# Both FFNs' down projections by seven block products in two of three slices, with five ring places and the down stage begun while the last pair is open

## The chip, the cores and the metric

The kernel runs on the 8 cores of one Trainium2 chip. Each core computes 1024 of the 8192 positions; nothing is exchanged between cores, as each also computes what it needs of the 32 positions ahead of its own (the halo). The metric is device time in microseconds (us) of the slowest core. A granted clock of 1.00 in the profile is TensorE's full speed.

## The reference, cut to what matters

```python
h = h + 0.5 * swiglu(rmsnorm(h, ffn1_norm), ffn1_w_gate, ffn1_w_up, ffn1_w_down)
# ... the mixers: one input projection, gated spatial mixing, a convolution, two projections
h = h + m @ w_out
h = h + 0.5 * swiglu(rmsnorm(h, ffn2_norm), ffn2_w_gate, ffn2_w_up, ffn2_w_down)
g = sigmoid(rmsnorm(h, ple_norm) @ w_ple_gate)
h = h + g * (p @ w_ple_proj)
out = rmsnorm(h, final_norm)

def swiglu(x, w_gate, w_up, w_down):
    return (silu(x @ w_gate) * (x @ w_up)) @ w_down
```

The width of h is 2048, that of an FFN 5632. Weights are float32 in memory and bfloat16 on TensorE.

## The kernel before, in words

**Layout.** Activations lie transposed: channels on the 128 partitions, positions along the free axis. A core's 1024 positions are two halves, A and B, of 512 columns. In FFN 1 the first 16 columns of each half are computed with the halo instead, so a large matmul has 496 columns there and 512 in FFN 2; the halo products have 64 columns. A matmul instruction multiplies a 128x128 weight block by one 128-row chunk of such columns, and sums into one of 8 PSUM banks.

**Slices.** The 44 chunks of 128 FFN channels are made in three slices of 16, 16 and 12 chunks (`SLICES`, line 28). A slice has a gate and up stage, which fills G (`gbufs`: k chunks by A and B, bfloat16), and a down stage, which multiplies G by `w_down` and adds half of the result to h. The residual h does not fit beside G and the inputs in slices 0 and 1; it is kept in DRAM (`hsp`) and passes through SBUF in windows of two 128-channel chunks (1 MB for A and B together).

**Seven products.** The gate and up stages work on pairs j (two FFN chunks; one 256-column tile of gate weights and one of up weights). The first 3 pairs of FFN 1 and the first 2 of FFN 2 (`LEAD`) are made plainly. From then on `strassen` (line 553 on PE) treats the weight tile as 2x2 blocks and the input as 2x2 blocks, and makes seven products of eight matmuls for gate and for up in the order 4, 3, 2, 5, 1, 6, 7 (`PRODUCTS`), where the plain form would need eight. The factors are sums of weight blocks (DVE, `w_sum`, line 1184: three of them, for 1, 6 and 7, into buffers of their own, `slots_of`; those of 2 and 5 in place in the ring) and sums of input blocks, made once. DVE combines the products in PSUM and in `tmp`; ACT copies product 4 and applies silu.

**Down stages.** `down_units` gives the order: eight rounds q, each with one 256-column tile of `w_down`, for A, for the halo (FFN 1) and for B. A round has 2 x 2 x 16 large matmuls into banks taken in turn, each bank read by one DVE operation that adds 0.5 of it to the window (lines 1333 to 1362). PE waits ahead of the first of them for the last block of G (line 627). Slice 2 has 12 chunks; its residual is loaded whole (`resident`).

**Queues.** Every weight tile (read as float32, 2 MB; written as bfloat16, 1 MB) is issued from POOL's queue in the order of `weight_order` into a ring of `NS` = 6 places: tile t goes to place t mod 6 once tile t-6 is free (line 1747), and DVE and PE wait on that place's semaphore. Where a pair's product 5 is done its tile is free; in a down round all uses of the tile must be done. SP's queue carries the windows (`windows`, line 1786): three places, each out as two transfers of 512 KB, then a wait for their landing, then two transfers in. Everything on a queue or an engine runs in the order written.

## Time and profile before

| | us |
|---|---|
| median of 3 runs (3018.7 to 3039.99) | 3021.1 |
| the profiled execution | 3019.74 |
| its span, slowest core (others 3013.6 to 3017.3) | 3018.2 |
| PE busy | 2944.5 |
| DVE busy | 1664.9 |
| ACT busy | 459.7 |
| POOL busy | 362.2 |

The profile is of one execution, on the slowest core. Busy time is a sum over stages with different limits, so a share of the whole span does not say what a stage waits for. FFN 1 runs from the start to about 950 us: its pair stages end at 267, 586 and 855 us, each followed by a down stage. FFN 2 runs from about 2016 to 2872 us, with pair stages that end at 2218, 2525 and 2782. Matmuls overlap, so the mean length of one (354 to 379 ns in the groups) is longer than the step from one to the next; the length of an uninterrupted piece of the chain over its count gives the step.

### The profile page before, as it was taken

How to read it: one execution, taken by the hardware profiler on the slowest of the kernel's cores; microseconds unless marked ns; L12 is line 12 of the kernel's file. 1: busy time of each engine (PE TensorE's matmuls, PEld its weight loads, DVE VectorE, ACT ScalarE, POOL GpSimd, SP SyncE). 2: the span in 40 equal slices, each digit the busy share in tenths (PEclk: the TensorE clock that was granted, in tenths of full speed). 3: DMA queues.
4: the chain of work that ended last, by engine and by line, in shares of the span. 5: the costliest groups of instructions: out<-in, count | busy, mean ns of one | idle time of the engine just before them, and what ended most of it. 6: DMA issues, size and time to landing. Idle time of an engine off the chain costs nothing.

```text
span 3018.2 us, 47930 instructions; the slowest of 8 cores (3013.6 to 3018.2 us)
## 1 busy us (share of the span) xinstructions
PE 2944.5 (98%) x18009; PEld 1401.5 (46%) x18009; DVE 1664.9 (55%) x2551; ACT 459.7 (15%) x781; POOL 362.2 (12%) x453
## 2 busy tenths in 40 slices
PE   5999999999999999999999999999999999999997
PEld 2544555455544544444444444444444444444445
DVE  2474256525646977742788752256632663265467
ACT  2110011100112121030012030121100110011233
POOL 0000000000022031110032110220000000000430
PEclk9999999999999999999999999999999999999999
DMA  8654864476477677888769889866558645855733
GB/s 193 129 95 92 212 144 85 84 200 142 81 213 163 119 135 145 149 148 152 139 117 164 151 165 195 187 140 128 92 117 222 127 84 120 203 111 122 147 61 112
DMA packets 81121, 421.29 MB, mean 140 GB/s; under 512 B 10368, under 2 KB 14720, under 8 KB 41856
## 3 DMA queue, kind: packets, MB, share of 16 engines
q0 software_dynamic: 40880, 291.26, 55.7%
q1 hardware_dynamic: 40016, 126.97, 12.2%
q8 instruction: 149, 2.44, 0.3%
q14 instruction: 76, 0.62, 0.1%
HBM read 650.72 MB, written 58.72 MB: 235 GB/s over the span
## 4 chain that ended last, share of the span: by engine, by line
PE 93%; DVE 3%; DMA 2%; issue 1%; ACT 0%; SPq 0%; POOL 0%; DVEq 0%; POOLq 0%; ACTq 0%
PE ps L507 54%; PE ps L577 30%; PE ps L700 7%; DMA low<-xT 1%; PE ps L669 1%; DMA ring<-f1g 1%; DVE low L1120 0%; DVE h L1120 0%; DVE h L1602 0%; PE ps L748 0%; DVE rs L1607 0%; PE ps L513 0%; DVE h L1362 0%; DVE rs L1115 0%; ACT sq L861 0%
## 5 line engine op out<-in xcount | busy, mean ns | idle before, releaser
L507 PE MATMUL ps<-low,ring 128*128 128x512 bf16 (+2 forms) x5440 | 1053.8, 354 | 5.8 <-DVE low L1293 5.7
L507 PEld LDWEIGHTS ps<-low,ring 128*128 128x128 bf16 x5440 | 481.3, 98 | 549.5 <-issue 17.5
L507 PE MATMUL ps<-h,ring 128*128 128x512 bf16 (+2 forms) x2432 | 509.6, 370 | 21.2 <-DVE h L1120 9.2
L507 PEld LDWEIGHTS ps<-h,ring 128*128 128x128 bf16 x2432 | 238.9, 98 | 284.8 <-issue 32.6
L1444 DVE SCALAR_TENSOR_TENSOR h<-low,dww_sb,h 128x512 f32<-128x512 bf16 x480 | 361.9, 819 | 0.0
L577 PE MATMUL ps<-low,ring 128*128 128x512 bf16 x1280 | 279.5, 379 | 0.9 <-DVE h L1362 0.9
L577 PE MATMUL ps<-h,ring 128*128 128x496 bf16 x1216 | 260.1, 372 | 0.0
L577 PEld LDWEIGHTS ps<-low,ring 128*128 128x128 bf16 x1280 | 125.2, 98 | 152.2 <-issue 1.4
L1362 DVE SCALAR_TENSOR_TENSOR low<-ps,low 128x496 f32<-128x496 f32 (+1 forms) x96 | 65.1, 679 | 218.3 <-PE ps L507 218.3
L1362 DVE SCALAR_TENSOR_TENSOR h<-ps,h 128x512 f32<-128x512 f32 (+1 forms) x96 | 65.6, 684 | 216.9 <-PE ps L507 216.6
L577 PEld LDWEIGHTS ps<-h,ring 128*128 128x128 bf16 x1216 | 117.7, 98 | 131.2
L1674 POOL TENSOR_TENSOR rs<-rs,sq 128x512 f32<-128x512 f32 x105 | 127.0, 1210 | 201.8 <-ACT sq L861 196.3
L1237 DVE TENSOR_TENSOR tmp<-tmp,ps 128x512 f32<-128x512 f32 (+1 forms) x78 | 53.0, 679 | 147.9 <-PE ps L577 147.9
L1752 POOL DMA_DIRECT2D ring<-win x96 | 51.8, 541 | 537.4 <-PE ps L507 391.9
L507 PE MATMUL ps<-ring,low 128*128 128x512 bf16 x512 | 113.6, 379 | 0.0
L700 PE MATMUL ps<-h,ring 128*128 128x512 bf16 x512 | 113.1, 379 | 0.0
L700 PE MATMUL ps<-low,ring 128*128 128x512 bf16 x512 | 112.8, 379 | 0.0
L1519 DVE TENSOR_TENSOR tmp<-tmp,ps 128x512 f32<-128x512 f32 x32 | 22.0, 687 | 160.7 <-PE ps L700 160.7
L909 ACT ACTIVATE tmp<-ps 128x512 f32<-128x512 f32 (+1 forms) x78 | 46.0, 591 | 341.8 <-PE ps L577 336.7
L1247 DVE TENSOR_TENSOR tmp<-tmp,ps 128x512 f32<-128x512 f32 (+1 forms) x78 | 53.0, 680 | 69.5 <-ACT tmd L915 53.7
L1018 ACT ACTIVATE tmp<-ps 128x512 f32<-128x512 f32 x64 | 37.8, 597 | 325.9 <-PE ps L507 325.8
L700 PEld LDWEIGHTS ps<-h,ring 128*128 128x128 bf16 x512 | 50.1, 98 | 61.1 <-issue 1.1
(172 smaller groups left out, 2653.9 us busy)
## 6 DMA issues: line engine op xcount, KB each, us to landing
ring<-win POOLq DMA_DIRECT2D x96, 1024.0 KB, 10.1
ring<-f1g POOLq DMA_DIRECT2D x22, 1024.0 KB, 10.8
ring<-f1u POOLq DMA_DIRECT2D x22, 1024.0 KB, 14.6
ring<-f2g POOLq DMA_DIRECT2D x22, 1024.0 KB, 10.4
ring<-f2u POOLq DMA_DIRECT2D x22, 1024.0 KB, 13.3
ring<-f1d POOLq DMA_DIRECT2D x16, 1024.0 KB, 12.0
hsp<-low SPq DMA_DIRECT2D x32, 512.0 KB, 11.9
h<-hsp SPq DMA_DIRECT2D x16, 1024.0 KB, 17.3
```

The lines of the kernel that those rows point to most:

```text
L507: ins = e.matmul(out, lhs(k), rhs(k), start=(first and k == 0), stop=(k == nk - 1), skip_group_check=True)
L577: ins = e.matmul(ps[:, b, lo:], w[:, k, :], xo[:, k, lo:], start=(k == 0 and m in (4, 3, 1, 6)), stop=(k == 7), skip_group_check=True)
L669: ins = e.matmul(ps[j * CR:(j + 1) * CR, CONV_BANKS[i], :], dg[p][rows, d, k, :], z_view(p, c)[rows, 2 + k:2 + k + TN], start=(k == 0), st ...
L700: ins = e.matmul(ps[:, b, :], wt[:, k, l * 128:(l + 1) * 128], src[:, k, :], start=(k == 0), stop=(k == NDC - 1), skip_group_check=True)
L909: e.activation(tP[g][:, lo:], ps[:, g, lo:], AF.Copy).then_inc(s4_ok, ev(s4_ok, (s, j, g)))
L1018: e.activation(tmp[:, i, :], ps[:, banks.where[use], :], AF.Sigmoid).then_inc(gate_ok, ev(gate_ok, use, [("bank", use)]))
L1237: e.tensor_tensor(tP[g][:, lo:], tP[g][:, lo:], ps[:, 2 + g, lo:], ALU.add).then_inc(st_ok, ev(st_ok, (s, j, "r", g)))
L1247: e.tensor_tensor(tQ[g][:, lo:], tP[g][:, lo:], ps[:, g, lo:], ALU.subtract).then_inc(st_ok, ev(st_ok, (s, j, "q", g)))
L1362: e.scalar_tensor_tensor(hd[:, x, c0 + l, lo:], ps[:, banks.where[use], lo:], 0.5, hd[:, x, c0 + l, lo:], ALU.mult, ALU.add).then_inc(h_ok ...
L1444: ins = e.scalar_tensor_tensor(R1[:, c, :], z[:, 2 + k:2 + k + TN], dww[:, c, k:k + 1], R1[:, c, :], ALU.mult, ALU.add)
L1674: e.tensor_tensor(rs[:, x, :], rs[:, x, :], sq[:, sqs.where.get((s, x, dc), 0), :], ALU.add).then_inc(sum_ok, ev(sum_ok, (s, x, dc), [("sq ...
L1752: e.dma_start(out=ring[:, t % NS, 0:nk_of(t) * 256], in_=wd[name][j]).then_inc(w_ld[t % NS], 16)
```

## The change

In slices 0 and 1 of both FFNs the down projection is made as the gate and up projections are: the tile of `w_down` is 2x2 blocks (8 k-chunks by 128 columns each), G is 2x2 blocks (8 k-chunks by A or B), and a round has seven products of eight matmuls, in the order 2, 5, 1, 4, 3, 7, 6, into banks 0 to 3 in even rounds and 4 to 7 in odd ones. Slice 2 keeps its plain form.

- **Weight sums** per round: five, as in a pair for one tile, made by DVE during the round before. Their buffers are eight (`wx`): four in `Cc` and four in the sixth ring place.
- **Ring.** FFN tiles use five places; other stages six. `place`, `turn` and `before` replace the division by `NS`. POOL's sums for the norms are tied to the tile that has been freed, as before. The sixth place is filled again behind the last product 7 of each FFN.
- **Sums of G** (`g_sum`): products 1, 3, 4, 6 and 7 need sums or differences of G blocks. They are made two chunks at a time, during the last three pairs, and the last two chunks behind the last G block.
- **PE** waits for parts of G at k = 0 and k = 6 of each product of round 0 only. The next round's halo product stands behind product 5.
- **ACT** copies product 2 of each round (`down_copy`): one `activation` with `Copy` from bank 0 or 4 to `tmp`, behind product 2 and behind the last use of that part of `tmp` two rounds before.
- **DVE** in a round: four combinations (r, q, q1, p), six additions to the window (two of them from `tmp`), the five sums for the next round; in round 7 the eight sums of the next pair instead. Within a pair the weight sums move: those for 5 are made in the pair itself, those for 7 at its end.
- **Windows.** Two places; each window is four pieces of 256 KB (half and chunk), which go out in two groups (A1 and B0; A0 and B1), each group followed by a wait for its landing and by the transfers in for the window after next.
- **Slice 2**: the wait for the last G block moves from the first to the eleventh matmul.

```diff
+    place, turn, before = [], [], []
+    at_slot, seen, held_by = -1, [0] * NS, [None] * NS
+    for key in order:
+        few = key[0][:2] in ("f1", "f2")
+        at_slot = (at_slot + 1) % NS
+        if few and at_slot == NS - 1:
+            at_slot = 0
+        if not place:
+            at_slot = NS - 1
+        seen[at_slot] += 1
+        place.append(at_slot)
+        turn.append(seen[at_slot])
+        before.append(held_by[at_slot])
+        held_by[at_slot] = len(place) - 1
+    def sum_slot(key, m):
+        if key[0] == "p":
+            return {6: key[2] % 2 * 2, 1: 4, 7: 6}[m] + key[3]
+        return {7: 0, 6: 1, 1: 4}[m] + key[2] % 2 * (1 if m == 1 else 2)
...
+        def down_h(s, i, q):
+            t, wt = weight((s, "d", i, q))
+            nk = SLICES[i][1] - SLICES[i][0]
+            if q == 0:
+                e.wait_ge(g_ok, at(g_ok, (s, H, SLICES[i][1] // 2 - 1)))
+            use = (s, "dh", i, q)
+            if i == 2:
+                b = bank(use)
+            else:
+                b = 4 * (q % 2) + 3 if q else 6
+                bank_at(b, use)
+            for l in range(2):
+                ins = mms(ps[:, b, l * HW:(l + 1) * HW], lambda k: wt[:, k, l * 128:(l + 1) * 128],
+                          lambda k: gh[:, k, :], nk, l == 0)
+            ins.then_inc(mm_ok, ev(mm_ok, use, [("w", t)] if i == 2 else ()))
+        def down_strassen(s, i, q):
+            lo = HE if s == "f1" else 0
+            n = 8 * i + q
+            t, _ = weight((s, "d", i, q))
+            f0 = SLICES[i][0]
+            for m, b in ((2, 0), (5, 1), (1, 2), (4, 0), (3, 1), (7, 3), (6, 2)):
+                b += 4 * (q % 2)
+                use = (s, "D", m, n)
+                if m in (2, 5, 1, 7):
+                    bank_at(b, use)
+                if m == 4:
+                    e.wait_ge(s4_ok, at(s4_ok, (s, "D", n)))
+                if m == 3:
+                    e.wait_ge(st_ok, at(st_ok, (s, "D", n, "r")))
+                if m == 6:
+                    e.wait_ge(st_ok, at(st_ok, (s, "D", n, "q1")))
+                if m not in (4, 3):
+                    e.wait_ge(ws_ok, at(ws_ok, ("d", s, n, m)))
+                w = weights_of(("d", s, n), m, t)
+                go = gop(s, m)
+                for k in range(8):
+                    if q == 0 and k in (0, 6):
+                        if m == 2:
+                            e.wait_ge(g_ok, at(g_ok, (s, A, f0 + 6)))
+                        elif m == 5:
+                            e.wait_ge(g_ok, at(g_ok, (s, B, f0 + (15 if k else 13))))
+                        else:
+                            e.wait_ge(gs_ok, at(gs_ok, (s, i, m, 3 if k else 2)))
+                    ins = e.matmul(ps[:, b, lo:], w[:, k, :], go[:, k, lo:], start=(k == 0 and m in (2, 5, 1, 7)),
+                                   stop=(k == 7), skip_group_check=True)
+                ins.then_inc(mm_ok, ev(mm_ok, use, [("w", t)] if m == 3 else
+                                       [("wsum", ("d", s, n, m))] if m in (1, 6, 7) else ()))
+                if m == 5 and s == "f1":
+                    if q < 7:
+                        down_h(s, i, q + 1)
+                    else:
+                        glu_h(s, pairs(s, i + 1)[0])
...
+                        for k in range(nk):
+                            if q == 0 and l == 0 and k == 0:
+                                e.wait_ge(g_ok, at(g_ok, (s, A, f1 - 4)))
+                            if q == 0 and l == 0 and k == nk - 2:
+                                e.wait_ge(g_ok, at(g_ok, (s, A, f1 - 2)))
+                            ins = e.matmul(ps[:, b, lo:], wt[:, k, l * 128:(l + 1) * 128], gbuf[:, k, x, lo:],
+                                           start=(k == 0), stop=(k == nk - 1), skip_group_check=True)
...
+        def g_sum(s, i, m, kp):
+            ks = slice(2 * kp, 2 * kp + 2)
+            g = gbufs[s]
+            lo = HE if s == "f1" else 0
+            g11, g12 = g[:, 2 * kp:2 * kp + 2, A, lo:], g[:, 2 * kp:2 * kp + 2, B, lo:]
+            g21, g22 = g[:, 8 + 2 * kp:10 + 2 * kp, A, lo:], g[:, 8 + 2 * kp:10 + 2 * kp, B, lo:]
+            f = SLICES[i][0] + 8 + 2 * kp
+            if m in (1, 3, 6):
+                e.wait_ge(g_ok, at(g_ok, (s, B, f + 1)))
+            if m in (4, 7):
+                e.wait_ge(g_ok, at(g_ok, (s, A, f)))
+            out = gop(s, m)[:, ks, lo:]
+            if s == "f2" and i == 0 and m == 4 and kp == 0:
+                for quad in range(3):
+                    e.wait_ge(h_sp[B][quad], 32)
+            if m == 4:
+                ins = e.tensor_tensor(out, g21, g11, ALU.subtract)
+            if m == 3:
+                ins = e.tensor_tensor(out, g12, g22, ALU.subtract)
+            if m == 1:
+                ins = e.tensor_tensor(out, g11, g22, ALU.add)
+            if m == 6:
+                ins = e.tensor_tensor(out, g12, g11, ALU.add)
+            if m == 7:
+                ins = e.tensor_tensor(out, g21, g22, ALU.add)
+            ins.then_inc(gs_ok, ev(gs_ok, (s, i, m, kp)))
...
+                if j > LEAD[s]:
+                    w_sum(("p", s, j, g), 5)
+            following(6)
...
+            earlier_g(4)
+            earlier_g(3)
...
+            following(1)
+            earlier_g(1)
+            if down:
+                w_sum(("d", s, 8 * i), 7)
+                w_sum(("d", s, 8 * i), 6)
...
+            earlier_g(6)
+            earlier_g(7)
+            if down:
+                w_sum(("d", s, 8 * i), 2)
+                w_sum(("d", s, 8 * i), 5)
+                w_sum(("d", s, 8 * i), 1)
...
+                g_sum(s, i, 1, 3)
...
+                g_sum(s, i, 4, 3)
+                g_sum(s, i, 3, 3)
+                g_sum(s, i, 7, 3)
+                g_sum(s, i, 6, 3)
+            following(7)
...
+            P, Q = tP[u], tQ[u]
+            w = win(s, u)
+            def following(m):
+                if q < 7:
+                    w_sum(("d", s, n + 1), m)
+            def next_pair(m, g):
+                w_sum(("p", s, pairs(s, i + 1)[0], g), m)
+            def residual(x, l, src):
+                return e.scalar_tensor_tensor(w[:, x, l, lo:], src, 0.5, w[:, x, l, lo:], ALU.mult, ALU.add)
+            def arrived(x, l):
+                v = hw_in[4 * u + 2 * x + l]
+                e.wait_ge(v, 16 * at(v, (s, n, x, l)))
+            if s == "f1":
+                for x in (A, B):
+                    for l in range(2):
+                        arrived(x, l)
+                halo_down(s, i, q, w, 0)
+            e.wait_ge(mm_ok, at(mm_ok, (s, "D", 5, n)))
+            e.wait_ge(s4_ok, at(s4_ok, (s, "D", n)))
+            e.tensor_tensor(P[:, lo:], P[:, lo:], ps[:, b + 1, lo:], ALU.add).then_inc(
+                st_ok, ev(st_ok, (s, "D", n, "r")))
+            following(7)
+            if q == 7:
+                next_pair(7, 0)
+                next_pair(7, 1)
+            e.wait_ge(mm_ok, at(mm_ok, (s, "D", 4, n)))
+            e.wait_ge(st_ok, at(st_ok, (s, "D", n, "r")))
+            e.tensor_tensor(Q[:, lo:], ps[:, b, lo:], P[:, lo:], ALU.subtract).then_inc(
+                st_ok, ev(st_ok, (s, "D", n, "q")))
+            arrived(A, 1)
+            residual(A, 1, ps[:, b, lo:]).then_inc(h_ok, ev(h_ok, (s, i, A, 2 * q + 1), [("bank", (s, "D", 2, n))]))
+            e.wait_ge(st_ok, at(st_ok, (s, "D", n, "q")))
+            e.tensor_tensor(Q[:, lo:], Q[:, lo:], ps[:, b + 2, lo:], ALU.add).then_inc(
+                st_ok, ev(st_ok, (s, "D", n, "q1")))
+            following(6)
+            if q == 7:
+                next_pair(6, 0)
+                next_pair(6, 1)
+            e.wait_ge(mm_ok, at(mm_ok, (s, "D", 3, n)))
+            e.tensor_tensor(P[:, lo:], ps[:, b + 1, lo:], P[:, lo:], ALU.subtract).then_inc(
+                st_ok, ev(st_ok, (s, "D", n, "p")))
+            arrived(B, 0)
+            residual(B, 0, ps[:, b + 1, lo:]).then_inc(h_ok, ev(h_ok, (s, i, B, 2 * q), [("bank", (s, "D", 5, n))]))
+            arrived(A, 0)
+            e.wait_ge(st_ok, at(st_ok, (s, "D", n, "q1")))
+            residual(A, 0, Q[:, lo:]).then_inc(st_ok, ev(st_ok, (s, "D", n, "h11")))
+            following(2)
+            following(5)
+            if q == 7:
+                next_pair(1, 0)
+                next_pair(2, 0)
+            e.wait_ge(mm_ok, at(mm_ok, (s, "D", 7, n)))
+            e.wait_ge(st_ok, at(st_ok, (s, "D", n, "h11")))
+            residual(A, 0, ps[:, b + 3, lo:]).then_inc(h_ok, ev(h_ok, (s, i, A, 2 * q), [("bank", (s, "D", 7, n))]))
+            arrived(B, 1)
+            e.wait_ge(st_ok, at(st_ok, (s, "D", n, "p")))
+            residual(B, 1, P[:, lo:]).then_inc(
+                st_ok, ev(st_ok, (s, "D", n, "h22"), [("tmp", (s, "DP", n)), ("tmp", (s, "DQ", n))]))
+            following(1)
+            if q == 7:
+                next_pair(2, 1)
+            e.wait_ge(mm_ok, at(mm_ok, (s, "D", 6, n)))
+            e.wait_ge(st_ok, at(st_ok, (s, "D", n, "h22")))
+            residual(B, 1, ps[:, b + 2, lo:]).then_inc(
+                h_ok, ev(h_ok, (s, i, B, 2 * q + 1), [("bank", (s, "D", 1, n))]))
+            if q == 7:
+                next_pair(1, 1)
...
+        def win_in(s, n, x, l):
+            q, v = n % 8, hw_in[4 * (n % 2) + 2 * x + l]
+            of = xTv[:, 2 * q + l, x * TN:x * TN + TN] if s == "f1" and n < 8 else hspv[:, x, 2 * q + l, :]
+            e.dma_start(out=win(s, n % 2)[:, x, l, :], in_=of).then_inc(v, 16 * ev(v, (s, n, x, l)))
+        def win_out(s, n, x, l):
+            i, q, v = n // 8, n % 8, hw_out[4 * (n % 2) + 2 * x + l]
+            e.wait_ge(h_ok, at(h_ok, (s, i, x, 2 * q + l)))
             if s == "f1":
                 e.wait_ge(hh_ok, at(hh_ok, (s, i, q)))
-            for x in range(2):
-                e.dma_start(out=hspv[:, x, 2 * q:2 * q + 2, :], in_=wins[s][:, n % 3, x, :, :]).then_inc(
-                    hw_out[n % 3], 16 * ev(hw_out[n % 3], (s, n, x)))
+            e.dma_start(out=hspv[:, x, 2 * q + l, :], in_=win(s, n % 2)[:, x, l, :]).then_inc(
+                v, 16 * ev(v, (s, n)))
         def windows(s):
             e.wait_ge(xn_ok, at(xn_ok, (s, B, NDC - 1)))
-            for n in range(3):
-                win_in(s, n)
+            for n in range(2):
+                for x, l in ((A, 1), (B, 0), (A, 0), (B, 1)):
+                    win_in(s, n, x, l)
             for n in range(16):
-                win_out(s, n)
-                e.wait_ge(hw_out[n % 3], 16 * at(hw_out[n % 3], (s, n, B)))
-                if n + 3 < 16:
-                    win_in(s, n + 3)
+                for two in (((A, 1), (B, 0)), ((A, 0), (B, 1))):
+                    for x, l in two:
+                        win_out(s, n, x, l)
+                    for x, l in two:
+                        v = hw_out[4 * (n % 2) + 2 * x + l]
+                        e.wait_ge(v, 16 * at(v, (s, n)))
+                        if n + 2 < 16:
+                            win_in(s, n + 2, x, l)
```

In the diff's DVE part `residual` adds 0.5 of a product or of a combination to the window, `arrived` waits for a piece of it, and `following` and `next_pair` make weight sums.

## Rows read from the trace of the kernel before

**Rows 1.** The page: busy time by engine, the chain by engine, one group (section 5).

```profile
PE 2944.5 (98%) x18009; PEld 1401.5 (46%) x18009; DVE 1664.9 (55%) x2551; ACT 459.7 (15%) x781; POOL 362.2 (12%) x453
...
PE 93%; DVE 3%; DMA 2%; issue 1%; ACT 0%; SPq 0%; POOL 0%; DVEq 0%; POOLq 0%; ACTq 0%
...
L1444 DVE SCALAR_TENSOR_TENSOR h<-low,dww_sb,h 128x512 f32<-128x512 bf16 x480 | 361.9, 819 | 0.0
```

**Rows 2.** Busy time by windows: start:end and length, engines, clock, DMA share, GB/s.

```profile
269.00:386.00 117.00, 116.73 (x834) 59.65 (x835) 28.47 (x62) 0.05 (x1) 4.23 (x8) 1.00 0.73 183
386.00:588.00 202.00, 200.33 (x1344) 100.44 (x1341) 128.78 (x210) 30.74 (x56) 8.45 (x16) 1.00 0.55 103
```

**Rows 3.** The chain of waits in order: start us, length us, what.

```profile
176.60 23.43 PE ps L577 x112
...
269.27 116.59 PE ps L507 x832
...
2093.06 124.49 PE ps L577 x576
2219.45 110.68 PE ps L507 x512
2331.06 193.56 PE ps L577 x896
```

**Rows 4.** Groups by form, 269 to 386 us: busy, mean ns, idle before.

```profile
L507 PE MATMUL ps<-low,ring 128*128 128x496 bf16 x512 | 108.6, 372 | 1.9 <-DVE low L1293 1.9
```

**Rows 5.** Timeline, 2300 to 2382 us: start, length, instruction, idle before it.

```profile
2330.22 0.69 DVE L1362 SCALAR_TENSOR_TENSOR h<-ps,h 128x512 f32<-128x512 f32 x1 [2.76 <-PE ps L507]
...
2331.06 13.97 PE L577 MATMUL ps<-low,ring 128*128 128x512 bf16 x64 [0.94 <-DVE h L1362]
...
2360.75 0.69 DVE L1237 TENSOR_TENSOR tmp<-tmp,ps 128x512 f32<-128x512 f32 x1 [3.70 <-PE ps L577]
...
2366.53 0.68 DVE L1251 TENSOR_TENSOR h<-tmd,ps 128x512 bf16<-128x512 f32 x1
2367.13 1.29 DVE L1200 TENSOR_TENSOR Cc<-ring 128x1024 bf16<-128x1024 bf16 x2
```

**Rows 6.** All DMA issues: KB of one transfer, median us to landing.

```profile
ring<-f1g POOLq DMA_DIRECT2D x22, 1024.0 KB, 10.8
ring<-f1u POOLq DMA_DIRECT2D x22, 1024.0 KB, 14.6
...
hsp<-low SPq DMA_DIRECT2D x32, 512.0 KB, 11.9
...
oT<-h SPq DMA_DIRECT2D x16, 256.0 KB, 2.4
```

**Rows 7.** Timeline of POOL near FFN 1's first pair.

```profile
140.25 0.53 POOL L1752 DMA_DIRECT2D ring<-f1g  x1 [14.20 <-PE ps L507]
```

**Rows 8.** Timeline of PE in FFN 1's first pair.

```profile
148.10 2.03 PE L507 MATMUL ps<-xnh,ring 128*128 128x64 bf16 x64
...
164.53 3.51 PE L577 MATMUL ps<-h,Cc 128*128 128x496 bf16 x16 [1.02 <-DVE tmp L1270]
```

**Rows 9.** DMA issues from 920 to 960 us.

```profile
ring<-win POOLq DMA_DIRECT2D x5, 1024.0 KB, 19.1
```

**Rows 10.** The DMA issue at 297.25 us.

```profile
low<-xT SPq DMA_DIRECT2D x1, 512.0 KB, 5.4
```

**Rows 11.** Busy time by windows, after the issues of 284.7 and of 298.6.

```profile
287.00:290.00 3.00, 3.00 (x16) 1.40 (x15) 0.67 (x1) 0.00 (x0) 0.00 (x0) 1.00 0.84 139
293.00:296.00 3.00, 3.00 (x16) 1.37 (x14) 0.68 (x1) 0.00 (x0) 0.00 (x0) 1.00 0.82 284
299.00:314.00 15.00, 15.00 (x101) 7.54 (x100) 3.12 (x7) 0.00 (x0) 0.67 (x2) 1.00 0.78 210
```

**Rows 12.** DMA queues from 269 to 386 us: packets, MB, share of 16 engines.

```profile
q0 software_dynamic: 1061, 7.64, 40.8%
q1 hardware_dynamic: 5024, 13.63, 31.9%
```

More of the change, by code:

```diff
@@ L946, in ffn @@
                     strassen(s, j, j + 1 if halo and j < js[-1] else None)
+                if i < 2:
+                    for q in range(8):
+                        down_copy(s, i, q)
+                        if halo and q == 7:
+                            silu_h(s, pairs(s, i + 1)[0])
             for x, q in down_units(2, halo):
@@ L1228, in strassen, with earlier_g @@
             f = 2 * j
-            def following(m, g):
-                if nj is not None:
-                    w_sum(s, nj, m, g)
+            js = pairs(s, i)
+            last = j == js[-1]
+            down = last and i < 2
+            jl = j - SLICES[i][0] // 2
+            kp = jl - 5 if i < 2 and jl >= 5 else None
+            def following(m):
+                if not last:
+                    for g in range(2):
+                        w_sum(("p", s, j + 1, g), m)
+            def earlier_g(m):
+                if kp is not None:
+                    g_sum(s, i, m, kp)
             for g in range(2):
@@ L1342, in ffn @@
+                    strassen(s, i, j, j + 1 if halo and j < js[-1] else None)
+                if i < 2:
+                    for q in range(8):
+                        down_strassen(s, i, q)
+                    continue
+                for x, q in down_units(i, halo):
+                    hd, c0 = hs[nxt][:, :, :, :], 2 * q
+                    if x != H and q % 2 == 0:
+                        e.wait_ge(h_ld[x][q // 2], 16 if halo else 48)
                     if x == H:
[L1343 removed]
```

325 lines of the change are left out of this document (171 added, 154 removed).

## The prediction, on record before the changed kernel ran

> **What bounds the kernel now.** I began with the page: PE is busy for 98% of the span, and the chain that ended last is 93% PE [rows 1]. The matmul is the path; what shortens PE's instruction stream shortens the kernel, unless a new wait takes its place. The table by stages then shows the reserve of the others [rows 2]: in a pair stage of the gate and up projections DVE is busy for 129 of 202 us, in a down stage for 28 of 117. There DMA is the fuller resource, 0.73 against 0.55. So the change takes PE work out of the stages where DVE has most room and DMA least.
>
> **Unit costs.** In FFN 2 896 matmuls of 512 columns take 193.56 us without a gap: 0.216 us each, 1.728 for a product of eight; in FFN 1 112 of 496 columns take 23.43: 0.209 and 1.673 [rows 3]. One slice's down stage of FFN 1 takes 116.59 us, 512 of its 832 matmuls are large (107.1) [rows 4], the other 320 small ones of the halo; 32 of the small belong to each round, (116.59-107.1)/10 = 0.95 us. DVE issues one 512-element operation per 0.60 us, a sum over a weight tile too (two take 1.29) [rows 5]. Its operation starts 0.32 us behind the product that it reads: the third product of the pair that starts at 2331.06+24.20 ends at 2360.44, and the add starts at 2360.75. From DVE's end to PE's start it is 0.15 (2330.91 to 2331.06); I take 0.2.
>
> **1. Matmuls removed: -54.5 us.** A round (one 256-column down tile) has 4 x 16 = 64 large matmuls before and 7 x 8 = 56 after. Sixteen rounds of FFN 1 by 1.673 are 26.8 us, sixteen of FFN 2 by 1.728 are 27.7.
>
> **2. Stage edges: -12.4 us, and 1 comes back.** Before, the down stage waits for the last gate product: PE's idle time is 1.9 us in FFN 1 [rows 4], and from 2217.55 to 2219.45 in FFN 2 [rows 3]. There are six such edges, 11.5 us in all. At 2331.06 PE also waited 0.94 for a bank [rows 5]. After, the first down product reads a finished half of G, so in slices 0 and 1 what is needed next is the sums over the last quarter of G. I put them in order from the last pair's end T, FFN 2: DVE comes to the add behind product 7 at T+0.3 (eight sums of 0.60 are queued ahead of it, behind products 1 and 6), writes the last G block to T+3.5, and ends the last sum at T+6.0. PE meanwhile does products 2, 5, 1 and 4 (to T+6.9); the fifth needs DVE's first add, T+6.0+0.7+0.2 = T+6.9. It meets to a few tenths; I take 0.25 for each of four edges, 1 us, bounds 0 and 6 (1.5 each, two DVE sums and a hand-over more). In slice 2 ten matmuls (2.1 us) run ahead of the wait of 1.9, so that is covered.
>
> **3. The loop through DVE in a round: +7 us.** After the fourth product (4) ends, DVE does seven operations before the weight sum that the next round's first product waits for: q, residual, q1, weight sum, p, residual, residual. FFN 2: 4 x 1.728 + 0.32 + 7 x 0.60 + 0.68 + 0.2 = 12.3 us against PE's 7 x 1.728 = 12.1. FFN 1: 4 x 1.673 + 0.95 + 0.32 + 7 x 0.59 + 0.67 + 0.2 = 13.0 against 12.66. That is 0.25 us in 28 of 32 rounds (the last of a slice has no follower): 7 us. The bounds are 0 (the hand-overs overlap) and 14 (a residual with both inputs in SBUF has no row of its own; the three-input form that reads SBUF alone takes 0.82 instead of 0.69 [rows 1, 5], and I allow that twice on the way). DVE's total, 16 or 17 operations in 12.3 us, is 85% and fits. The eight sums of the next pair in round 7 take the place of five and end before that pair's third product. ACT's one copy a round (0.60) is free under products 5 and 1; without that cover it would stand in front of the fourth.
>
> **4. Five places: +1.8 us.** A tile of up weights is now issued when the gate tile one pair earlier frees, and PE's halo matmuls need it 18 us later (25.3 a pair, less 13.9, plus 6.7); such tiles land in 10.8 and 14.6 us [rows 6], so this is hidden in the steady pairs. It is not in FFN 1's first pair. Tile u4 moves to the issue at 140.25 [rows 7]; the first of two tiles lands in 10.8, at 151, and PE asks for it at 148.1 [rows 8]: +2.8. The sums of that pair for product 1 now lie behind q1, which takes away the 1.02 us that product 7 waited. Net 1.8; bounds -1.0 and +6 (a landing of 15). In FFN 2's first pair no halo asks, and DVE has time to spare. The weight queue of POOL is passed by one place everywhere; at the ends of the FFNs the first tile of the next stage is issued about 23 us before its use, where tiles land in a median of 19.1 [rows 9], so I cost that at nothing; without that margin each us more would show.
>
> **5. Residual windows: +7 us.** Two windows in four pieces of 256 KB take the place of three. SP now waits for two landings of outgoing pieces in series in a round, and the window of round n must go out and come in before round n+2. In FFN 1 the halo's residual wants all four pieces at its round's start. Piece B0 is written 11.7 us after its round began; SP sends A0 and B1 only when it has landed; then those must land and come in: 11.7+3h against two rounds and 3.3, 29.1. In FFN 2 the last pieces are wanted at 24.6+10.9 = 35.5. What is h, the way of a piece? From below 2.4 us (256 KB to oT), from above 11.9 (512 KB out [rows 6]). A 512 KB piece that met an idle queue landed in 5.4 [rows 10]. I take it between 5 and 7 us: from 0 to 3.6 us late in each of the six pairs of rounds of FFN 1 that wait for a window on its second use, 1.2 in the mean, none in FFN 2: 7 us. The ends: 0 for h up to 5.8, and 167 for 11.5 (rival B).
>
> What shares the way: after an issue of both at 284.7, DMA moves 139 GB/s at 0.84 busy, about a weight tile's own rate (1.05 MB in some 6.3 us), and six us later 284 at 0.82 [rows 11]. The outgoing window hardly moves while the tile does. The packet times agree: q0's 1061 packets take 0.408 of 16 engines' 117 us, 0.72 each; q1's 5024 take 0.12 [rows 12]. A turn of both is 0.8 us, a piece has 8 packets of 2 KB an engine, so it needs 0.7 us alone and 6.5 beside a tile. The Trainium skill ("DMA: Bandwidth & Descriptors", Queues, rings and completion order) says each DMA engine takes turns between its queues packet by packet; the trace agrees. By that rule smaller pieces don't pass a tile sooner; were each of the three legs caught in full beside one, h would be near 8.5 with the fixed part, and the whole gain gone. Only one or two of three can be caught, as a tile is in flight 7 of 12.6 us.
>
> **Sum.** -54.5-12.4+1+7+1.8+7 = -50.1 us. The profiled execution took 3019.7 (span 3018.2); less 50.1 it is 2969.6. The median of the three runs shown is 1.4 higher: I forecast 2971 us.
>
> **Rivals.** **A, DMA's throughput becomes the round.** A round's traffic (a tile, a window in, one out) keeps DMA busy for 0.78 of 15 us, 11.7 us [rows 11]; before, a round was (107.1+7.6)/8 = 14.3. If a round cannot go below 13.7, the 32 are longer by 1.05 and 1.6, 42 us, in which the loop of step 3 is hidden, so 3021-54.5-12.4+1+1.8+42 = 2999. For: DMA would be at 0.9. Against: tiles may lag, with some 42 us from a tile's issue to its first use in the down stage (four rounds less the eight us between product 3 and product 5). The Trainium skill ("HBM Reference") gives a core of a streaming pair about 358 GB/s; by it the 4.2 MB of a round would take an estimated 11.7 us, under the round, so it speaks for the forecast. **B, the windows' way back sets the pace: slower.** With h = 11.5 each pair of rounds is late by 11.7+34.5-29.1 = 17 in FFN 1 and 10.7 in FFN 2, three times in each of four slices: 167 us, and the total 3131. It decides from h = 5.8; at 8.5 it eats the gain. For: the order of SP's waits and [rows 11]; against: [rows 10] and the 2.4. **C, the tile for the halo is late in every pair**, should it take 19 us as tiles at the first projection do [rows 9]: 1 us in FFN 1's 19 pairs, 2990. Against: there other traffic runs. **D, nothing stalls at all**: steps 3 and 5 and the new edges at zero: 3021-54.5-12.4+1.8 = 2956. **E, the change does not do what it says** (the products are issued as before): 3021; the diff replaces the matmul loop, so hardly.
>
> **Chances.** Forecast, 2960 to 2995: 0.62. D 0.12, A 0.10, C 0.03, B 0.11 (0.04 of it a partial B between 2991 and 3051), E 0.02. The range that leaves out at most two in ten is 2950 to 3000. About 1% (30 us) can be told from no change in a measurement of this kernel. Faster than 2991: forecast and D whole, a share of A and C: 0.80. Within 1%: most of A and C, E and partial B: 0.12. Slower: 0.08.
>
> **What would show it.** The down stage of FFN 2 at about 99 us for 448 matmuls (12.1 to 12.6 a round), of FFN 1 at 104 to 107; no wait of 1.9 us ahead of them; DVE at 85% there. Step 3 is wrong if PE waits for nothing at a round's start or for over 0.5; step 5 if DVE waits for DMA longer than 2 us in FFN 1 or at all in FFN 2; A if DMA stands at 0.95 and PE waits for ring tiles; step 4 if PE's halo products wait for ring in pairs beyond the first. A granted clock below 1.00 [rows 2] in the down stages would upset all of it.

## The result and the profile after

The changed kernel took 3048.0 us in the median of 16 runs (the fastest 3040.6), the kernel before 3020.1 beside it. In some runs the chip holds the cores of one die at a lower clock and the time is longer: these are left out of every ratio and of every median below (3044.8 and 3019.1 us here). The ratio is 1.0101, with a 95% interval of 1.0078 to 1.0124. The change is slower by 1.0%, where I had forecast 2971 us and 1.7% faster.

The page of the kernel after, its slowest core: engines, chain, the down products' groups, and the outgoing window pieces (median us to landing last).

```profile
span 3039.1 us, 49467 instructions; the slowest of 8 cores (3029.9 to 3039.1 us)
PE 2909.8 (96%) x17753; PEld 1375.9 (45%) x17753; DVE 1912.6 (63%) x2983; ACT 479.6 (16%) x813; POOL 359.8 (12%) x453
...
PE 76%; DMA 14%; DVE 5%; issue 3%; SPq 1%; ACT 0%; DVEq 0%; POOL 0%; POOLq 0%; ACTq 0%
...
L653 PE MATMUL ps<-low,ring 128*128 128x496 bf16 x640 | 148.1, 385 | 30.0 <-DVE tmp L1499 28.0
L653 PE MATMUL ps<-h,ring 128*128 128x512 bf16 x640 | 147.1, 390 | 27.8 <-DVE ring L1322 26.9
...
hsp<-h SPq DMA_DIRECT2D x64, 256.0 KB, 7.2
hsp<-low SPq DMA_DIRECT2D x64, 256.0 KB, 6.4
```

Against [rows 1], PE is no longer the whole path: 93% of the chain has become 76%, and DMA stands there with 14%. The down products (L653) have 57.8 us of idle time in front of them. The releaser named is DVE, but DVE waits itself, for window pieces. The timeline of PE shows the form of it: first rounds of slice 0 in FFN 1, then later ones (start, length, instruction, idle before it).

```profile
267.76 3.51 PE L653 MATMUL ps<-low,ring 128*128 128x496 bf16 x16
...
280.66 3.51 PE L653 MATMUL ps<-low,ring 128*128 128x496 bf16 x16
...
293.55 3.51 PE L653 MATMUL ps<-low,ring 128*128 128x496 bf16 x16
...
303.18 1.83 PE L653 MATMUL ps<-low,ring 128*128 128x496 bf16 x8 [1.84 <-DVE tmp L1499]
...
319.41 3.25 PE L653 MATMUL ps<-low,ring 128*128 128x496 bf16 x8 [3.15 <-DVE tmp L1499]
...
325.84 3.51 PE L653 MATMUL ps<-low,ring 128*128 128x496 bf16 x16
329.19 1.10 PE L528 MATMUL ps<-low,ring 128*128 128x64 bf16 x32
330.12 3.51 PE L653 MATMUL ps<-low,ring 128*128 128x496 bf16 x16
336.61 3.18 PE L653 MATMUL ps<-low,ring 128*128 128x496 bf16 x8 [2.98 <-DVE tmp L1499]
339.63 3.51 PE L653 MATMUL ps<-low,Cc 128*128 128x496 bf16 x16
342.98 3.51 PE L653 MATMUL ps<-low,ring 128*128 128x496 bf16 x16
...
386.30 1.83 PE L653 MATMUL ps<-low,ring 128*128 128x496 bf16 x8 [0.48 <-DVE tmp L1499]
```

The down stage begins at 267.76 without a wait. The first two rounds take 12.9 us each, a later one 17.1 (325.84 to 342.98). Of the 4.2 us more, 3.0 are the wait, and some 1.3 are the eight matmuls behind it: 3.18 us, where eight took 1.83 in the last round, behind a wait of 0.48.

The chain of waits in the same stretch (start, length, what):

```profile
311.41 8.14 DMA hsp<-h
319.55 0.02 issue
319.56 0.02 SPq L2050
319.58 0.43 issue
320.01 0.33 SPq L2028
...
321.46 7.24 DMA hsp<-h
328.73 0.04 issue
328.76 0.33 SPq L2028
...
329.73 6.87 DMA hsp<-low
336.64 0.04 issue
336.67 0.38 SPq L2028
...
337.68 7.33 DMA hsp<-low
```

From 321.46 on neither DVE nor PE stands in the chain. It is SP's own loop: wait for a landing (about 7.2), issue two pieces in and two out (1.0), wait for the next landing. Two such turns are a round, 321.46 to 337.68 = 16.2 us; PE's waits end 16.2 and 17.2 us apart (303.18, 319.41, 336.61). All four converted down stages, from the start of the first matmul of a product to the start of the last (us):

| stage | after | no outgoing pieces (below) |
|---|---|---|
| FFN 1, slice 0 | 123.3 | 103.8 |
| FFN 1, slice 1 | 120.9 | 104.0 |
| FFN 2, slice 0 | 116.5 | 98.2 |
| FFN 2, slice 1 | 117.7 | 98.2 |

In FFN 2 the same loop shows as a few long waits: the first four rounds live on the windows that are there at the start, then one wait of 8.81 us comes. DVE waits for an incoming piece (first line), PE for DVE (second), and the chain runs from 2241.15 to 2325.35 through SP's turns alone, ten of them, 8.4 us each (third and fourth line, its ends).

```profile
2300.13 0.69 DVE L1486 SCALAR_TENSOR_TENSOR low<-tmp,low 128x512 f32<-128x512 f32 x1 [8.70 <-DMA low<-hsp]
...
2301.57 10.69 PE L653 MATMUL ps<-h,ring 128*128 128x512 bf16 x40 [8.81 <-DVE ring L1322]
...
2241.15 7.60 DMA hsp<-low
...
2325.35 12.79 DMA hsp<-h
```

### The profile page after: what moved, and what is told of

Same layout as the page of the kernel before. It is cut to its first block, busy times and chain, and to the rows that moved or that the text cites. A ratio compares the mean times of both kernels' runs of the same rounds, so it can differ in the third digit from the quotient of the medians.

```text
span 3039.1 us, 49467 instructions; the slowest of 8 cores (3029.9 to 3039.1 us)
## 1 busy us (share of the span) xinstructions
PE 2909.8 (96%) x17753; PEld 1375.9 (45%) x17753; DVE 1912.6 (63%) x2983; ACT 479.6 (16%) x813; POOL 359.8 (12%) x453
## 4 chain that ended last, share of the span: by engine, by line
PE 76%; DMA 14%; DVE 5%; issue 3%; SPq 1%; ACT 0%; DVEq 0%; POOL 0%; POOLq 0%; ACTq 0%
PE ps L528 33%; PE ps L598 29%; PE ps L788 7%; DMA hsp<-h 6%; DMA hsp<-low 5%; PE ps L719 4%; DMA low<-xT 1%; PE ps L757 1%; DMA ring<-f1g 1%; DVE h L1226 1%; DMA h<-hsp 1%; DVE low L1226 1%; SPq L2028 1%; SPq L2035 0%; PE ps L653 0%
## 5 line engine op out<-in xcount | busy, mean ns | idle before, releaser
L528 PE MATMUL ps<-low,ring 128*128 128x512 bf16 (+1 forms) x4032 | 764.8, 348 | 2.8 <-DVE low L1715 2.8
L528 PEld LDWEIGHTS ps<-low,ring 128*128 128x128 bf16 x4032 | 347.5, 98 | 396.4 <-issue 16.2
L598 PE MATMUL ps<-low,ring 128*128 128x512 bf16 x1920 | 419.1, 379 | 2.1 <-DVE ring L1322 1.3
L598 PE MATMUL ps<-h,ring 128*128 128x496 bf16 x1824 | 388.4, 372 | 0.1
L598 PEld LDWEIGHTS ps<-low,ring 128*128 128x128 bf16 x1920 | 187.5, 98 | 230.0 <-issue 4.9
L598 PEld LDWEIGHTS ps<-h,ring 128*128 128x128 bf16 x1824 | 177.0, 98 | 199.4 <-issue 1.3
L528 PE MATMUL ps<-h,ring 128*128 128x496 bf16 (+2 forms) x1024 | 203.5, 354 | 16.0 <-DVE h L1226 9.7
L653 PE MATMUL ps<-low,ring 128*128 128x496 bf16 x640 | 148.1, 385 | 30.0 <-DVE tmp L1499 28.0
L653 PE MATMUL ps<-h,ring 128*128 128x512 bf16 x640 | 147.1, 390 | 27.8 <-DVE ring L1322 26.9
L528 PEld LDWEIGHTS ps<-h,ring 128*128 128x128 bf16 x1024 | 100.7, 99 | 111.3 <-issue 24.2
L1381 DVE TENSOR_TENSOR tmp<-tmp,ps 128x512 f32<-128x512 f32 (+1 forms) x78 | 52.8, 678 | 97.5 <-PE ps L598 97.5
L653 PEld LDWEIGHTS ps<-h,ring 128*128 128x128 bf16 x640 | 63.0, 100 | 111.5 <-issue 43.1
L788 PE MATMUL ps<-h,ring 128*128 128x512 bf16 x512 | 113.1, 379 | 0.0
L788 PE MATMUL ps<-low,ring 128*128 128x512 bf16 x512 | 112.8, 379 | 0.0
L653 PEld LDWEIGHTS ps<-low,ring 128*128 128x128 bf16 x640 | 61.3, 100 | 107.6 <-issue 48.5
L719 PE MATMUL ps<-h,ring 128*128 128x512 bf16 x384 | 83.2, 379 | 0.0
## 6 DMA issues: line engine op xcount, KB each, us to landing
ring<-win POOLq DMA_DIRECT2D x96, 1024.0 KB, 10.4
ring<-f2g POOLq DMA_DIRECT2D x22, 1024.0 KB, 12.1
ring<-f1d POOLq DMA_DIRECT2D x16, 1024.0 KB, 10.4
```

Source lines behind the costliest of these rows:

```text
L528: ins = e.matmul(out, lhs(k), rhs(k), start=(first and k == 0), stop=(k == nk - 1), skip_group_check=True)
L598: ins = e.matmul(ps[:, b, lo:], w[:, k, :], xo[:, k, lo:], start=(k == 0 and m in (4, 3, 1, 6)), stop=(k == 7), skip_group_check=True)
L653: ins = e.matmul(ps[:, b, lo:], w[:, k, :], go[:, k, lo:], start=(k == 0 and m in (2, 5, 1, 7)), stop=(k == 7), skip_group_check=True)
L719: ins = e.matmul(ps[:, b, lo:], wt[:, k, l * 128:(l + 1) * 128], gbuf[:, k, x, lo:], start=(k == 0), stop=(k == nk - 1), skip_group_check= ...
L788: ins = e.matmul(ps[:, b, :], wt[:, k, l * 128:(l + 1) * 128], src[:, k, :], start=(k == 0), stop=(k == NDC - 1), skip_group_check=True)
L1381: e.tensor_tensor(tP[g][:, lo:], tP[g][:, lo:], ps[:, 2 + g, lo:], ALU.add).then_inc(st_ok, ev(st_ok, (s, j, "r", g)))
```

## The experiments

Theory 1: the windows' way out and back, a chain in series through SP with two places, sets the round. Theory 2: DMA's throughput does. Theory 3: the loop through DVE does. Theory 4: five ring places or small pieces do. The texts on record count a round's traffic in DRAM: a weight tile read as float32 (2.1 MB) and a window in and out (1 MB each), 4.2 MB, or 3.1 without the way out. The profile's GB/s count the tile as it is written, in bfloat16 (1 MB), so 3.1 and 2.1 MB.

**All outgoing pieces ahead of the waits.**

```diff
-                for two in (((A, 1), (B, 0)), ((A, 0), (B, 1))):
-                    for x, l in two:
-                        win_out(s, n, x, l)
-                    for x, l in two:
-                        v = hw_out[4 * (n % 2) + 2 * x + l]
+                four = ((A, 1), (B, 0), (A, 0), (B, 1))
+                for x, l in four:
+                    win_out(s, n, x, l)
+                for x, l in four:
+                    v = hw_out[4 * (n % 2) + 2 * x + l]
```

> In each round SP sends all four pieces of the window as they are written and only then waits for the landings, where the changed kernel waits for the first two landings before it sends the last two. Same transfers, same bytes. Theory 1 (the way of a window, out and back in, is a chain of waits in series through SP, and its length sets the round): one of the two outgoing landings leaves the series, so a round of FFN 1 loses up to the 4.2 us by which it now exceeds 12.9 (rounds 4 to 7 of slice 0 took 17.1), and of the some 70 us that the windows cost at least half comes back: 2975 to 3010 us, DMA spans of the window pieces far less in the chain of waits. Theory 2 (DMA throughput of weights and windows together bounds the round): nothing changes, 3035 to 3050. Theory 3 (the DVE loop): nothing changes, 3035 to 3050.

Measured: 2994.5 us, ratio to the kernel before 0.9915 (0.9878 to 0.9952). The four stages took 113.0, 111.3, 109.1 and 101.8 us. No byte less was moved, and 50 us came back (3044.8 to 2994.5). Theory 1 stands; theories 2 and 3, as the cause of the changed kernel's loss, fall. The landings got longer, 10.0 and 8.9 us where they had been 7.2 and 6.4: four pieces are under way together. It is the series that cost, not the single landing.

**The halo's residual later, on top of it.** In DVE's round:

```diff
-            if s == "f1":
-                for x in (A, B):
-                    for l in range(2):
-                        arrived(x, l)
-                halo_down(s, i, q, w, 0)
...
             following(7)
             if q == 7:
                 next_pair(7, 0)
                 next_pair(7, 1)
+            if s == "f1":
+                for x in (A, B):
+                    for l in range(2):
+                        arrived(x, l)
+                halo_down(s, i, q, w, 0)
```

> As the run before, and in FFN 1 the halo's residual, which needs all four pieces of the window, stands behind the sum for product 7 instead of at the round's start: some 4 us more for the last piece. Theory 1: FFN 1's rounds come to 12.9 to 13.1, the total 0 to 20 us below the run before, 2965 to 3000. Theory 2 and 3: as the run before, 3035 to 3050. If FFN 1's rounds get longer than the run before, the halo's later write holds the bank of product 7.

Measured: 2984.7 us, 0.9884 (0.9862 to 0.9907); FFN 1's stages fell to 108.1 and 107.8, 13.5 us a round. FFN 2's, where the edit changes nothing, took 104.5 and 109.9 (109.1 and 101.8 in the run before), so single stages of FFN 2 differ by some 8 us between executions. Within the range of theory 1, though rounds of 12.9 to 13.1 were not reached.

**The halo's residual later, alone.** The same diff of DVE's round, with SP's order of the change.

> The changed kernel with one edit: in FFN 1 the halo's residual, which needs all four pieces, stands behind the sum for product 7 in place of the round's start; SP's order is that of the change. Theory 1: a round is then 14 to 15 in FFN 1 where SP's two landings of some 7 us in series allow no less, and nothing changes in FFN 2: 3025 to 3040. If the pieces' late arrival alone were the cause and not SP's series, FFN 1's whole loss (about 30 us) would come back: 3010 to 3020.

Measured: 3057.1 us in one run, no faster than the changed kernel; FFN 1's stages took 128.4 and 125.6, 16.0 and 15.7 a round. The pieces' due time was moved by 4 us and nothing was gained. I had expected a round of 14 to 15; it is SP's loop of 16 that stayed. PE's waits only changed their name, as its idle time by releaser in L653 shows:

```profile
  DVE ring L1322: 32.4, 11
  DVE hh L1466: 30.8, 11
```

Product 7 now waits for the bank that the halo's residual (L1466) frees. So the due time of a window, on which my step 5 was built, was not what decided, though the new wait for the bank keeps this from being a test of the due time alone.

**The same traffic without the round trip.** Outgoing pieces are read from `rs`.

```diff
-            e.dma_start(out=hspv[:, x, 2 * q + l, :], in_=win(s, n % 2)[:, x, l, :]).then_inc(
+            e.dma_start(out=hspv[:, x, 2 * q + l, :], in_=rs[:, x, :]).then_inc(
...
-                        v = hw_out[4 * (n % 2) + 2 * x + l]
-                        e.wait_ge(v, 16 * at(v, (s, n)))
                         if n + 2 < 16:
                             win_in(s, n + 2, x, l)
+                        if n:
+                            v = hw_out[4 * ((n - 1) % 2) + 2 * x + l]
+                            e.wait_ge(v, 16 * at(v, (s, n - 1)))
...
```

> The outgoing pieces are read from a tile that nobody writes (the norm's scale), so the output is not the reference's, and a new piece comes in as soon as the old one was sent: same transfers, sizes and bytes, but no round trip. Theory 1: the whole window cost goes, 2955 to 2985 us, rounds of 12.9 in FFN 1 and 12.3 in FFN 2. Theory 2 (throughput): the rounds stay at 14.5 to 17, 3025 to 3050. Theory 3 (the DVE loop alone): 3035 to 3050.

Measured: 2978.9 us, 0.9864 (0.9825 to 0.9903). Between theory 1's bounds. SP still waits in each round, for the landings of the round before, and PE still waited up to 5.7 us in FFN 1's slice 1 (a stage of 116.0), so this run has no way out and back for a window, but is not free of waits.

**No outgoing pieces.**

```diff
                     for x, l in two:
-                        win_out(s, n, x, l)
-                    for x, l in two:
-                        v = hw_out[4 * (n % 2) + 2 * x + l]
-                        e.wait_ge(v, 16 * at(v, (s, n)))
+                        i, q = n // 8, n % 8
+                        e.wait_ge(h_ok, at(h_ok, (s, i, x, 2 * q + l)))
+                        if s == "f1":
+                            e.wait_ge(hh_ok, at(hh_ok, (s, i, q)))
                         if n + 2 < 16:
                             win_in(s, n + 2, x, l)
...
```

The last two rounds of each FFN are still sent out, at the end.

> Window pieces only come in (in FFN 1 all from the input), none goes out except those of the last two rounds of each FFN, so the output is not the reference's. Half the window bytes and no round trip. Theory 1: equal to the run before within 10 us, 2955 to 2985. Theory 2: faster than the run before by 20 us or more, since bytes fall from 4.2 to 3.1 MB a round, with the run before above 3010. Theory 3: 3035 to 3050.

Measured: 2963.2 us in one run. That is 16 below the run with all traffic: theory 1 had allowed 10, so the outgoing bytes, or the waits for their landings that the run before kept, still cost something. The granted clock (the column before the DMA share) and GB/s of the two kernels in the same down stages, first the changed kernel:

```profile
269.00:391.00 122.00, 107.52 (x730) 52.11 (x729) 75.91 (x147) 5.58 (x10) 4.22 (x8) 0.94 0.72 175
2230.00:2346.00 116.00, 99.29 (x447) 43.32 (x446) 75.73 (x124) 5.41 (x9) 4.24 (x8) 0.96 0.72 173
```

and without outgoing pieces:

```profile
269.00:373.00 104.00, 103.23 (x738) 51.62 (x736) 78.29 (x151) 5.57 (x10) 4.23 (x8) 1.00 0.62 149
2193.00:2291.00 98.00, 96.84 (x439) 43.01 (x447) 76.63 (x126) 5.41 (x9) 4.23 (x8) 1.00 0.66 158
```

DMA at 0.72 in the slow stages is no full resource. PE, which hardly pauses in the second kernel, keeps its clock at 1.00.

**Half the bytes, the order of the change.** Columns `0:c` of a piece move:

```diff
+            c = TN if n < 2 else TN // 2
...
+            c = TN // 2 if n < 8 else TN
```

The first line is that of the pieces in, the second that of the pieces out.

> The changed kernel with the order of the change, but from the third round on incoming pieces carry half their columns, and outgoing ones too in slice 0 (the output is not the reference's): 128 KB each. If the way of a piece is a fixed round trip, slice 0 of FFN 1 stays at some 123 us and the total at 3035 to 3050. If it goes by bytes, its own or those of the weight tile beside it: landings of 3.5 to 5 us in slice 0, its rounds at 13 to 14 us, and the total 2985 to 3015.

Measured: 3007.6 us in one run; outgoing pieces of 128 KB landed in 4.0 and 4.8 us, slice 0's stages took 110.3 and 110.7. In slice 1, where whole pieces went out (5.9 and 5.2 us), they took 115.9 and 117.6. Two turns of 4.4+1.0 are 10.8 us, below the round of the matmuls; yet slice 0's rounds took 13.8, and in FFN 2 one of the halved pieces landed only after 10.4 us, with a wait of PE of 8.6 behind it. So the middle landing goes largely by bytes, single ones do not, and the series still shows where they are long.

**The kernel before with two window places.** 

```diff
...
-                e.dma_start(out=wins[s][:, n % 3, x, :, :], in_=of).then_inc(
+                e.dma_start(out=wins[s][:, n % 2, x, :, :], in_=of).then_inc(
...
-                if n + 3 < 16:
-                    win_in(s, n + 3)
+                if n + 2 < 16:
+                    win_in(s, n + 2)
```

> The kernel before with two window places in place of three and nothing else changed: matmuls, pieces of 512 KB, the order of SP's waits and the six ring places stay. Theory 1 (two places, with the round trip in series behind the end of a round, set the pace): the window of round n is written at the end of its round of 14.3 us, lands about 12 us later and comes back in 5 to 10, while round n+2 wants it 14.3 us after that end; 3 to 8 us late in up to six of eight rounds of each slice, so 3035 to 3150. Theory 4 (the change's cost lies in the small pieces, in the five ring places or in the sums, not in the number of places): no change, 3015 to 3025.

Measured: ratio 1.0027 (0.9992 to 1.0061), so -2 to +18 us; PE's idle time ahead of the pairs' first products grew from 0.9 to 4.3 us in FFN 2 and from none to 2.7 in FFN 1. The number of places alone does not make the change's 77 us; theory 1's 15 us is at the edge of the interval. SP waits there once in a round, 12.1 us a time in one FFN (193.9 in 16 waits) and 11.4 in the other, under the round of 14.3. It is the change's two groups of pieces, each with a wait of its own, that made two waits of it.

**Outgoing pieces from ACT's queue**, on top of the halo's later place; `act_out` is `win_out` on ACT, and SP keeps the waits and the pieces in.

```diff
                         down_copy(s, i, q)
+                        for x, l in ((A, 1), (B, 0), (A, 0), (B, 1)):
+                            act_out(s, 8 * i + q, x, l)
...
```

> As the run with the halo later (outs first, then landings), but ACT sends the outgoing pieces from its own queue, each behind its copy of the round; SP only waits for landings and brings pieces in. In that run DMA was busy for 0.90 of the 80 us from 300 on and 0.93 of the 40 from 2230 on, where it was 0.77 and 0.65 in the changed kernel. If the rest of the loss (2987 against 2963 with no outgoing pieces) is queueing behind one another in SP's queue: 2965 to 2980. If it is DMA's throughput, or weight tiles now get a smaller share and come late: 2980 to 3000, with DMA at 0.9 still.

Measured: 2991.4 us, 0.9869 (0.976 to 0.998). No better than the same from SP's queue, and DMA is full in FFN 2:

```profile
2230.00:2270.00 40.00, 38.44 (x178) 16.94 (x176) 29.19 (x48) 1.79 (x3) 2.08 (x4) 1.00 0.98 230
2270.00:2340.00 70.00, 67.11 (x310) 29.79 (x309) 50.53 (x81) 6.52 (x11) 2.64 (x5) 1.00 0.99 224
```

Queueing on SP was not the rest of the loss. At 0.98 busy the engines move 230 GB/s, so the 3.1 MB of a round need 13.5 us, an estimate, and more than the round of 12.3.

**Two pieces of 512 KB for a window**, outs first, halo later.

```diff
-            e.dma_start(out=hspv[:, x, 2 * q + l, :], in_=win(s, n % 2)[:, x, l, :]).then_inc(
+            e.dma_start(out=hspv[:, x, 2 * q:2 * q + 2, :], in_=win(s, n % 2)[:, x, :, :]).then_inc(
...
-                for x, l in four:
-                    win_out(s, n, x, l)
+                for x in (A, B):
+                    win_out(s, n, x)
```

> Halo later and all outgoing pieces ahead of the waits, and each window moves in two pieces of 512 KB in place of four of 256 KB (a row of an outgoing piece is then 4 KB and not 2 KB). Same bytes. In the run with four pieces DMA was busy for 0.90 and 0.93 at 230 and 228 GB/s; in the kernel before a window of large pieces moved 284 GB/s at 0.82 [rows 11]. If DMA's throughput on small packets is what is left of the loss (2987 against 2963): 2970 to 2982, with DMA under 0.85 in the down stages. If it is the round trip still: the first piece leaves 4 us later, the same or slower, 2985 to 3005. Both theories: faster than the kernel before.

Measured: 2983.8 us, 0.9871 (0.9851 to 0.9891); stages of 109.5, 108.2, 102.9 and 102.7, DMA 0.94 and 222 GB/s from 2230 to 2270. The same as four pieces within the intervals. The small packets were not what bounds it. This and the run with four pieces are the fastest kernels with the whole computation, both about 1.2% faster than the kernel before.

**One more weight sum in DVE's loop**, on the kernel without outgoing pieces.

```diff
             if m == 6:
+                if key[0] == "d":
+                    e.tensor_tensor(out, w21, w11, ALU.subtract).then_inc(ws_ok, ev(ws_ok, key + ("again",)))
+                    e.wait_ge(ws_ok, at(ws_ok, key + ("again",)))
                 ins = e.tensor_tensor(out, w21, w11, ALU.subtract)
```

> The run without outgoing pieces (its down stages took 103.8 and 98.3 us, and the total 2963), with one weight sum of DVE done twice in each of the 32 down rounds, inside the chain from the fourth product to the next round's first: 0.68 us and a hand-over of up to 0.2 more. If the loop through DVE sets the round, as step 3 of the prediction has it (12.3 us of loop against 12.1 of matmuls), 28 rounds get longer by 0.7 to 0.9: stages of 109 to 110 and 104 to 105, total 2980 to 2990. If the loop has slack of a whole operation: no change, 2960 to 2967. Between: the slack is the difference, by stage length.

Measured: 2991.5 us, 0.9899 (0.9879 to 0.9919), stages of 109.6, 109.5, 104.2 and 104.1. Each grew by 5.5 to 5.9 us, some 0.8 in each of seven followed rounds, which is the whole of the operation and its hand-over:

```profile
283.91 3.51 PE L653 MATMUL ps<-low,ring 128*128 128x496 bf16 x16 [0.81 <-DVE ring L1325]
...
297.60 1.62 PE L653 MATMUL ps<-low,ring 128*128 128x496 bf16 x7 [0.89 <-DVE ring L1325]
```

The loop through DVE has no slack.

## Why the prediction was wrong, step by step

**Step 1 (matmuls removed, -54.5)** and **step 3 (DVE's loop, +7)** came out together in the kernel without outgoing pieces; no run separates them. A round of FFN 2 there (start, length, instruction):

```profile
2217.74 8.79 PE L653 MATMUL ps<-h,ring 128*128 128x512 bf16 x39
2226.37 3.62 PE L653 MATMUL ps<-h,Cc 128*128 128x512 bf16 x16
2230.01 8.79 PE L653 MATMUL ps<-h,ring 128*128 128x512 bf16 x39
```

12.27 us against the 12.3 of the loop that I had added up; in FFN 1 12.90 against 13.0, where matmuls and halo alone are 12.66. Its stages of 98.2 and of 103.8 and 104.0 us are the 99 and the lower end of 104 to 107 that I had named. DVE's share there missed: 76.6 of 98 us (0.78), not 85%. The added sum shows that it is the loop, at the edge of PE's own time.

**Step 2 (edges, -12.4, +1 back)** held where I looked: the down stage starts at 267.76 and at 2229.71 without the 1.9 us [rows 3, 4], and what the first rounds lose there is a wait of 0.36 us in the kernel without outgoing pieces (at 2200.18), and 0.7 for both slices of FFN 2 in the changed one.

**Step 4 (five places, +1.8)** held: in FFN 1's first pair PE waited 2.4 us for the late tile (2.8 expected), and product 7 no longer waits its 1.02 [rows 8].

```profile
148.93 2.03 PE L528 MATMUL ps<-xnh,ring 128*128 128x64 bf16 x64 [2.38 <-DMA ring<-f1u]
```

**Step 5 (windows, +7) failed.** The kernel without outgoing pieces, 2963.2 in one run, is where the sum stands without this step (2971-7 = 2964). The changed kernel's profiled execution, 3040.6, lies 77 us above: the term is 77, between the value that I took and the upper end of 167. The four stages hold 74 of it. The forecast gave a chance of 0.04 to a partial rival B between 2991 and 3051 us, and that is where the kernel came out. The sign that I had named for step 5, DVE waiting for DMA at all in FFN 2, is there with 8.70 us. Two things were wrong in the step.

The first is h. I took 5 to 7 us for the way of a piece; its landing took 7.2 and 6.4 and SP's issues 1.0 more, 8.2 in all. By my own formula that is 11.7+24.6-29.1 = 7.2 us a pair of rounds in FFN 1, rival B, or 43 us in six pairs, where FFN 1 lost 36.4. So in FFN 1 the size of h alone would account for the loss. In FFN 2 it would not: the formula gives 11.7+24.6-35.5 = 0.8 a pair, some 5 us, and FFN 2 lost 37.7.

The second, and the one that decides, is the question that I asked. I compared a window's way with the two rounds until it is wanted again, a matter of latency. SP waits for two landings in series in every round, so a round can't be shorter than 2h, however many places there are and however late a piece is wanted: 16.4 us at h = 8.2, against 12.9 and 12.3. The bound is h = 6.4 in FFN 1 and 6.1 in FFN 2, where I had computed slack until 35.5 us and put down "none". FFN 2 lost 18.3 us in slice 0 (116.5-98.2), as FFN 1 lost 19.5; neither loses the difference in all eight rounds, which I read as the two windows present at the start of a slice covering the first ones. The sentence "SP now waits for two landings of outgoing pieces in series in a round" stood in the step, and its product with the number of rounds did not. The run with the order of SP's waits changed gave back 50 us; the halo's due time moved alone gave nothing.

**What PE's pauses cost besides.** Of the 77 us, 58 are idle time of PE ahead of down products (62.2 with the 4.4 of the `Cc` group, against 4.0 without outgoing pieces); most of the rest goes with a lower clock. The matmuls of L653 took 148.1 and 147.1 us, in the run with large pieces 139.2 and 141.0 for the same counts: 15 us more of busy time, at a granted clock of 0.94 to 0.99 in the four stages where the other run has 1.00. I had named a granted clock below 1.00 as what would upset the sum, and had given it no term.

**Rival A (throughput)** did not decide in the changed kernel (DMA at 0.72). It does in the repaired ones: at 0.81 to 0.99 busy in FFN 2's down stages they stay 21 us (large pieces) to 31 us (outs first) above the kernel without outgoing pieces, and the best of them, 2984, is 13 above my 2971. How much of that is bytes and how much a remaining round trip is not shown: the run that keeps every byte and no trip is 16 us above, but it keeps waits for landings too. The Trainium skill ("HBM Reference") gives a core of a streaming pair about 358 GB/s. In these stages the trace stays below it: 230 GB/s at 0.98 busy, or an estimated 310 with the tile counted as it is read (4.2 MB in 13.5 us), so a round of full traffic takes 13.5 us and not the 11.7 worked out from the page, and my sentence that it spoke for the forecast does not hold. Other stages move more: the changed kernel 270 GB/s at 0.99 from 869 to 909 us. The other page cited, "DMA: Bandwidth & Descriptors" (Queues, rings and completion order), has engines take turns between queues by packet. No run tests that: the landings of 10.0 us with four pieces under way, and of 4.0 and 4.8 at half size, are those of one queue, and how much of a landing the tile beside it causes was not tried. **Rivals C, D and E**: PE waited for a weight tile once, not in every pair; D's 2956 was nearly reached only by leaving transfers out; E did not occur.

## What to carry to other kernels

For a queue that issues, waits for a landing and issues again, write down two conditions, not one: the latency of a buffer's way against its due time, and the sum of all waits in series in a period against the period. Splitting a transfer into groups with a wait each can lengthen the series even though each landing gets shorter (two of 7.2 for one of 11.9); issue everything first and wait afterwards. When an engine is the path, a pause can cost more than its length: those of 3 us here came with slower matmuls behind them, while those of 0.8 to 0.9 us in the run with one more sum cost their own length.

## What the runs showed of the hardware

- A 256 KB piece out landed in 7.2 and 6.4 us with two under way, 10.0 and 8.9 with four; one of 128 KB in 4.0 and 4.8; one of 512 KB in 8.6 in the repaired kernel, and in 11.9 in the kernel before.
- Eight 496-column matmuls behind a pause of 2.98 us took 3.18 us in place of 1.83, and the granted clock of the stage was 0.94; in stages with no pause over 0.4 us it was 1.00, and so it was with pauses of up to 1.63 us in the run with large pieces. That the pause is the cause is read from such rows, not from a run made for it.
- With weights on one queue and windows in and out, DMA moved 230 GB/s at 0.98 busy with the windows on two hardware queues, 228 at 0.93 from one in pieces of 256 KB and 222 at 0.94 in pieces of 512 KB (2230 to 2270 us).
